# Residue norm of a hybrid attention block: squares summed on GpSimd, norm turned with the values, and products of ones first

### Which function is being tuned?

```python
h = rmsnorm(x, norm1_g)                    # x: 1024 tokens x 1024, float32
aq, ak, av, gq, gk, gv, gr, glr, ga, gb = split(h @ w_in)
attn_out = dilated_attention_mixer(rope(aq), rope(ak), av)   # (window, dilation): (128,1) (512,4) (2048,16)
o_gla = rmsnorm(gla_chunked(gq, gk, gv, log_sigmoid(glr @ w_gate_lr + b_gate) / 16)) * silu(gr)
mix = sigmoid(ga) * (attn_out @ w_branch_a) + sigmoid(gb) * (o_gla @ w_branch_b)
x = x + mix @ w_out
g, u = split(rmsnorm(x) @ w_ffn_in)
x = x + (silu(g) * u) @ w_ffn_down
out = rmsnorm(x)
# rmsnorm(x, g) = x * rsqrt(mean(x * x) + 1e-6) * g
```

### What was edited?

TensorE multiplies ones by ones twelve times (128 x 256 outputs, written to a bank that is overwritten later) before the first keys. ScalarE squares the residue rows right after the last of their roundings, before the fourth weight unit; before, it did so between units of the first values. VectorE's reduction of the squares from eight slabs to one is gone: GpSimd adds eight slabs to two in three adds, and TensorE sums these two in two products, ahead of the second part of the first values. Root, reciprocal and turn move from the linear queries into the first values; the buffer of the sums is dropped.

```diff
--- before.py
+++ after.py
@@ -65,6 +65,7 @@
 AHEAD = 3
 LATE_AHEAD = (2, 4, 5, 6, 7, 8, 8, 8)
 FFN_AHEAD = 4
+WARM_UPS = 12
 MIDDLE_AHEAD = 4
 GLA_AHEAD = 5
 
@@ -238,7 +239,6 @@
 
         x3_raw = sb("x3_raw", 160, [P, KC, SUB])
         sq3 = sb("sq3", 168, [P, KC, SUB])
-        sums3 = sb("sums3", 181, [P, SUB])
         k12 = sb("k12", 160, [P, HEADS, SUB])
         v12 = sb("v12", 164, [P, 2, HALF])
         p12 = sb("p12", 168, [P, HEADS, SUB])
@@ -471,6 +471,13 @@
             pool.dma_start(b_gate, bgate).then_inc(bias_loaded, 16)
             pool.wait_ge(bias_loaded, 16)
             pool.tensor_scalar(neg_b_gate, b_gate, -1.0, None, ALU.mult).then_inc(neg_bias_ready, 1)
+            for t in range(2):
+
+                pool.wait_ge(squared3, t + 1)
+                pool.tensor_tensor(sq3[:, 4 * t:4 * t + 2, :], sq3[:, 4 * t:4 * t + 2, :],
+                                   sq3[:, 4 * t + 2:4 * t + 4, :], ALU.add).then_inc(reduced3, 1)
+            pool.wait_ge(reduced3, 2)
+            pool.tensor_tensor(sq3[:, 0:2, :], sq3[:, 0:2, :], sq3[:, 4:6, :], ALU.add).then_inc(reduced3, 1)
 
             pool.wait_ge(q_roped, 3)
             pool.dma_start(glr_raw[:, :, :], wglr).then_inc(glr_loaded, 16)
@@ -624,6 +631,26 @@
             def residue_tiles(t_hi):
                 return lambda k, t: t_hi[:, t, k, :]
 
+            def warm_up():
+
+                pe.wait_ge(consts_set, 2)
+                for _ in range(WARM_UPS):
+                    pe.matmul(ps[:, 7, 0:2 * P].rearrange("p (a n) -> p a n", a=2), ones[:, :],
+                              ones[:, :].rearrange("p (a n) -> p a n", a=1).to_broadcast([P, 2, P]), start=True, stop=True)
+
+            def sum_squares():
+
+                pe.wait_ge(reduced3, 3)
+                for k in range(2):
+                    mm = pe.matmul(ps[:, 7, 0:SUB], ones[:, :], sq3[:, k, :], start=(k == 0), stop=(k == 1))
+                mm.then_inc(summed3, 1)
+
+            def turn_norms():
+                pe.wait_ge(ident_loaded, 16)
+                pe.wait_ge(rstd3_ready_b, 1)
+                turn([rstd3_b[:, t * P:(t + 1) * P] for t in range(2)],
+                     lambda t: ps[:, 7, SUB + t * P:SUB + (t + 1) * P], turned3)
+
             def first_keys():
 
                 flat = banks(2, HEADS * SUB // HALF)
@@ -643,17 +670,11 @@
                                                stop=(k == KC - 1 and a is w_lo), skip_group_check=True)
                     mm.then_inc(multiplied, 1)
 
+            warm_up()
             first_keys()
-            values("v1", [(4, consts_set, 2), (5, consts_set, 2)], residue_tiles(h3_hi), residue_tiles(h3_lo), {})
-            pe.wait_ge(reduced3, 1)
-            pe.matmul(ps[:, 7, 0:SUB], ones[:, :], sums3[:, :], start=True, stop=True).then_inc(summed3, 1)
-            for j in range(4):
-                token_unit("gq", j, bank(0), h3_hi[:, 1, :, :], h3_lo[:, 1, :, :])
-                if j == 2:
-                    pe.wait_ge(ident_loaded, 16)
-                    pe.wait_ge(rstd3_ready_b, 1)
-                    turn([rstd3_b[:, t * P:(t + 1) * P] for t in range(2)],
-                         lambda t: ps[:, 7, SUB + t * P:SUB + (t + 1) * P], turned3)
+            values("v1", [(4, consts_set, 2), (5, consts_set, 2)], residue_tiles(h3_hi), residue_tiles(h3_lo),
+                   {2: sum_squares, 7: turn_norms})
+            own("gq", 0)
 
             def turn_linear_queries():
                 pe.wait_ge(ident_loaded, 16)
@@ -1110,14 +1131,16 @@
             for k in range(KC):
                 act.wait_ge(x3_loaded[k // 2], 16)
                 act.activation(h3_hi[:, :, k, :], x3_raw[:, k, :].rearrange("p (t n) -> p t n", t=2), ACT.Copy, scale=gain1[:, k:k + 1]).then_inc(h3_rounded, 1)
+                if k == KC - 1:
+                    for t in range(2):
+                        act.activation(sq3[:, 4 * t:4 * t + 4, :], x3_raw[:, 4 * t:4 * t + 4, :], ACT.Square)\
+                            .then_inc(squared3, 1)
                 if k % 2:
                     round_until(k // 2)
-            for t in range(2):
-                round_until(FIRST["v1"] + t)
-                act.activation(sq3[:, 4 * t:4 * t + 4, :], x3_raw[:, 4 * t:4 * t + 4, :], ACT.Square).then_inc(squared3, 1)
-            round_until(LAST["gq"])
+            round_until(FIRST["v1"] + 1)
             act.wait_ge(summed3, 1)
             root_of(rstd3_b[:, :], ps[:, 7, 0:SUB], root3)
+            round_until(LAST["gq"])
             ahead("gq")
             group_done(act, "gq")
             act.wait_ge(rstd3_ready, 1)
@@ -1451,13 +1474,10 @@
                                          ALU.mult, ALU.subtract).then_inc(h3_ready, 1)
                 if k % 2:
                     split_until(k // 2)
-            split_until(LAST["v1"] - 1)
-            dve.wait_ge(squared3, 2)
-            dve.tensor_reduce(sums3[:, :], sq3[:, :, :].rearrange("p k n -> p n k"), AX.X, ALU.add).then_inc(reduced3, 1)
-            split_until(LAST["gq"] - 1)
+            split_until(LAST["v1"] - 2)
             dve.wait_ge(root3, 1)
             dve.reciprocal(rstd3_b[:, :], rstd3_b[:, :]).then_inc(rstd3_ready_b, 1)
-            split_until(LAST["gq"] + 1)
+            split_until(FIRST["gq"] + 1)
             dve.wait_ge(turned3, 1)
             dve.tensor_copy(rstd3_tok, ps[:, 7, SUB:HALF:P]).then_inc(rstd3_ready, 1)
             split_until(LAST["gq"] + 1)
```

### What does the profiler show before the change?

How to read it: one execution, slowest core, us unless ns; L and a number is a source line. 1 busy time by engine, 2 the same in 40 slices (tenths; PEclk the granted TensorE clock), 3 DMA queues, 4 the chain that set the end, 5 groups by cost and what they waited for, 6 DMA issues and landing times.

```text
span 436.7 us, 5893 instructions; the slowest of 8 cores (433.9 to 436.7 us)
## 1 busy us (share of the span) xinstructions
PE 415.9 (95%) x2210; PEld 345.9 (79%) x2210; DVE 338.8 (78%) x454; ACT 285.2 (65%) x400; POOL 17.6 (4%) x36
## 2 busy tenths in 40 slices
PE   2989999999999999999999999999999999999994
PEld 2968998896978778878887798898887788888763
DVE  2579889865559596788957678955999999888795
ACT  4665768648824186366758667547677978776774
POOL 1100000000200000100300002000000000000000
PEclk9999999999999999999999999999999999999999
DMA  7999999995622100104939999987999999999971
GB/s 201 253 337 326 341 292 277 302 328 154 230 86 66 50 6 2 30 2 133 296 68 331 335 318 330 314 248 195 293 324 325 348 317 326 322 341 330 305 283 48
DMA packets 29083, 102.75 MB, mean 235 GB/s; under 512 B 3584, under 2 KB 3712, under 8 KB 29056
## 3 DMA queue, kind: packets, MB, share of 16 engines
q1 hardware_dynamic: 27216, 96.62, 69.7%
q10 hardware_dynamic: 1152, 4.19, 3.0%
q0 software_dynamic: 688, 1.58, 1.3%
HBM read 101.85 MB, written 0.52 MB: 234 GB/s over the span
## 4 chain that ended last, share of the span: by engine, by line
PE 77%; DMA 7%; DVE 7%; ACT 5%; SPq 2%; issue 1%; ACTq 0%
PE ps L595 18%; PE ps L917 8%; PE ps L549 8%; PE ps L551 8%; PE ps L550 8%; DMA raw<-wstream 7%; DVE wbuf L1371 4%; PE ps L572 3%; PE ps L574 3%; PE ps L573 3%; PE ps L930 2%; PE ps L606 2%; PE ps L1006 2%; ACT wbuf L1043 2%; PE ps L1008 2%; PE ps L1007 2%
## 5 line engine op out<-in xcount | busy, mean ns | idle before, releaser
L1371 DVE TENSOR_TENSOR wbuf<-raw,wbuf 128x1024 fp32r<-128x1024 f32 x170 | 203.3, 1235 | 31.1 <-ACT wbuf L1043 30.5
L1043 ACT ACTIVATE wbuf<-raw 128x1024 fp32r<-128x1024 f32 x170 | 171.9, 1055 | 37.3 <-DMA raw<-wstream 29.5
L549 PE MATMUL ps<-wbuf,h_hi 128*128 128x512 f32 x168 | 67.6, 402 | 2.0 <-DVE wbuf L1371 1.6
L551 PE MATMUL ps<-wbuf,h_lo 128*128 128x512 f32 x168 | 65.6, 390 | 0.0
L550 PE MATMUL ps<-wbuf,h_hi 128*128 128x512 f32 x168 | 65.6, 390 | 0.0
L595 PE MATMUL ps<-ht_hi,wbuf 128*128 128x512 f32 (+3 forms) x256 | 60.0, 356 | 0.0
L595 PEld LDWEIGHTS ps<-ht_hi,wbuf 128*128 128x128 f32 x256 | 44.3, 188 | 6.7
L549 PEld LDWEIGHTS ps<-wbuf,h_hi 128*128 128x128 f32 x168 | 31.6, 188 | 12.2 <-DVE wbuf L1371 4.4
L595 PE MATMUL ps<-ht_lo,wbuf 128*128 128x512 f32 (+3 forms) x128 | 37.1, 371 | 0.0
L551 PEld LDWEIGHTS ps<-wbuf,h_lo 128*128 128x128 f32 x168 | 31.5, 188 | 6.9
L550 PEld LDWEIGHTS ps<-wbuf,h_hi 128*128 128x128 f32 x168 | 31.6, 188 | 5.7
(11 more groups left out here) (246 smaller groups left out, 687.2 us busy)
## 6 DMA issues: line engine op xcount, KB each, us to landing
raw<-wstream SPq DMA_DIRECT2D x162, 512.0 KB, 10.7
xt_raw<-xt SPq DMA_DIRECT2D x8, 512.0 KB, 16.3
x_all<-xtok ACTq DMA_DIRECT2D x8, 512.0 KB, 6.5
raw<-xblk SPq DMA_DIRECT2D x8, 512.0 KB, 8.7
x_raw<-x3t SPq DMA_DIRECT2D x4, 256.0 KB, 7.8
x<-xtok SPq DMA_DIRECT2D x1, 512.0 KB, 7.6
gain_sb<-gain SPq DMA_DIRECT2D x1, 512.0 KB, 8.2
gainf_sb<-gainf SPq DMA_DIRECT2D x1, 512.0 KB, 9.7
```

What stands on the lines that cost most here:

```text
L549: pe.matmul(dst, x_hi[:, k, :], w_lo[:, kk, :], start=first, stop=False)
L551: mm = pe.matmul(dst, x_lo[:, k, :], w_hi[:, kk, :], start=False, stop=last)
L1043: act.activation(rounded_or_low[WHI[u]][:, :], raw[RAW[u]][:, :], ACT.Copy).then_inc(rounded, 1)
L1371: dve.tensor_tensor(rounded_or_low[RAW[u]][:, :], raw[RAW[u]][:, :], rounded_or_low[WHI[u]][:, :].bitcast(F32), ALU.subtract).then_inc(spl ...
```

### How long did it take before?

| | before |
|---|---|
| median of 3 runs | 453.48 us (435.82, 453.48, 470.1) |
| profiled execution | 438.49 us, span 436.7 us on the slowest core |
| TensorE (PE) busy | 415.9 us, 95% |
| VectorE (DVE), ScalarE (ACT), GpSimd (POOL) busy | 338.8, 285.2, 17.6 us |
| chain of waits, by engine | PE 77%, DMA 7%, DVE 7%, ACT 5% |
| PE busy from 25.71 to 32.56 us | 5.74 of 6.85 us |
| PE busy from 35.64 to 60 us | all of 24.36 us |
| DMA share from 15 to 50 us | 0.98 to 1.01 |
| eight products of the first keys, from 8.58 and from 20.77 us | 2.08 and 1.12 us |
| granted TensorE clock, all slices | 1.00 of 2.4 GHz |

### What happened to the run time?

Run time went up by 1.1%.

| | before | after |
|---|---|---|
| median of 5 runs | 436.42 us | 441.12 us |
| ratio of times | | 1.0109, 95% interval 1.0091 to 1.0127 |
| profiled execution: time, span of the slowest core | 438.49, 436.7 us | 440.15, 438.3 us |
| first products of the values begin, mean of 8 cores | 22.9 us | 22.6 us |
| linear queries begin, mean of 8 cores | 34.8 us | 39.1 us |

The kernel became 1.1% slower, 4.7 us. (The median of before, 436.42 us, is that of five runs: the three of the table before and two more.) Some executions of any of these kernels, the one before included, are some per cent longer at a lower granted clock, so a time is set only against times of the kernel before at a like clock.

What follows compares the result with a forecast made beforehand. TensorE was taken to set the time from about 36 us: linear queries 1.6 us later, less 0.4 us of norm products, leave 1.1 us at the end. Forecast 454.6 us, range 434 to 467, within 2% at 0.93.

Steps and rivals of the forecast that it cites:

- Slower, and through when the linear queries begin: TensorE reaches the linear queries at 37.2 us, 1.6 us later than before; 1.1 us stays at the end, 0.2%.
- the term of 0.4 us: Linear queries: the norm products that stood there are gone, which gives back 0.4 us of the 1.6 us delay.
- The gain of the ones is lost: Keys: about 1.3 us less TensorE work, lost since the fourth weight block landed only at 17.65 us.
- the stand for GpSimd: First values: GpSimd's three adds end at 27.4 us, TensorE wants them at 25.9 and stands about 1.5 us.
- What follows the sum: Values: two products 0.8, root 0.4, reciprocal 1.75, third split 1.23, then 5.5 us of values and turn.
- The baseline: Start of the linear queries in the kernel before, taken as 35.64 us.
- what the removed reduction had cost: VectorE's sum of the squares, 3.89 us, made the split behind it late; TensorE stood 1.11 us.
- The range: Whole kernel: 434 to 467 us, taken from the level; the three times of before spread from 435.82 to 470.1.
- the level: Time of the kernel before, on which the forecast was set: the median of its first three runs.
- the step of 1.1 us: Whole kernel: the slowdown that stays at the end, 1.1 us or 0.2%.

### Why was the prediction wrong in size?

**The main cause.** The kernel is 4.7 us slower (436.4 to 441.1 us) mainly because TensorE, which bounds it, stands still for GpSimd's sum of the squares. GpSimd waited for a 2 KB gate bias ahead of its adds, began them at 23.2 to 25.1 us though the squares were there at about 19, and ended them at 27.5 to 28.9; TensorE stood 1.45 to 3.41 us, 2.8 in the mean of the cores. With nothing moved but the adds, to a place ahead of that wait, the stand was gone, the linear queries began at 36.9 us instead of 39.1, and the ratio to the kernel before fell from 1.0109 to 1.0048: a little over half of the loss.

**Slower, and through when the linear queries begin: right in kind.** I had them begin 1.6 us later, and 0.4 us of that given back at once, since norm products that had stood among them had moved away: 1.1 us at the end. They begin 4.3 us later in the mean of the cores (34.8 to 39.1). Where the kernel before is at 60 us the delay is 3.6 us. 0.5 us of it went within the linear queries themselves, so the term of 0.4 us was right; at 395 us the delay is still 3.7 us. The mean span of a core over several runs grew by 4.2 us (432.85 to 437.07).

**The gain of the ones is lost: right, for another reason.** The first eight products of the keys took 1.30 us instead of 2.08. I had the gain lost because the fourth weight block lands late. With the ones alone added to the kernel before, the values started 0.7 us earlier all the same (22.7 to 22.0 us on four cores at full clock), so the landing does not hold all of it back. In the changed kernel the squares stand ahead of the rounding of that block and take the gain away: the values start at 22.6 us with the ones and at 22.8 without them, and started at 22.9 in the kernel before. I had put them 1.0 us later, from one core, and on that core they were 0.9 us later.

**The step that failed: the stand for GpSimd, put at 1.5 us and measured at 2.8 (3.1 to 3.4 on four of the cores).** The sum began at 28.3 us in the mean instead of 27.4, and TensorE was ready for it at 25.5 instead of 25.9. I had three adds of 1.2 us from 23.8 us, done at 27.4. On core 1 the bias landed then, but the multiply of the bias took 1.29 us where it had taken 0.22; on cores 2 and 5 two adds took 3.5 us instead of 2.5; on cores 0, 4 and 7 GpSimd went on behind the bias only at 24.3 to 24.6. An add itself was 1.26 us, near the estimate. The Trainium skill, "GPSIMD Engine Reference", 4.1 Engine selection, prefers VectorE for an elementwise add and puts GpSimd at about half its speed for two inputs; the trace agrees, with 1.26 us for 512 columns beside VectorE's 1.23 us for a two-input pass over 1024. I had also read the wait for the bias as a given, when it was the one thing that an order of two statements could move.

**A term that was missing: the clock after the stand.** On five of eight cores the granted clock fell to its lower level, 1.2 GHz, behind the stand, and a product of the values took 0.43 us instead of 0.23 until about 33 us. From the start of the sum's products to the linear queries these cores took 10.96 to 11.28 us, the three others 10.37: 0.6 to 0.9 us. The slowest core counts, and four of these five were the slowest. The Trainium skill, "TensorE: Matmul & The Clock Gate", Part 1, says that the lower rate is the default of the array and activity releases it; the trace agrees, as the clock fell behind the idle time and came back under load.

**What follows the sum was nearly right.** I had 9.8 us from the adds' end to the linear queries (two products, root, reciprocal ahead of the third split, the values, the turn); from the start of the products it was 10.37 us where the clock held. TensorE stood 0.66 us for the third split, behind the 1.75 us reciprocal.

**The baseline, and what the removed reduction had cost.** I read one core of before, on which the linear queries began at 35.66 us; it was among the two latest, and the mean was 34.8. That alone hid 0.8 us of the loss: on that very core the delay was 3.5 us (to 39.2). On that core TensorE had stood 1.11 us for the split behind VectorE's reduction of the squares, and I took this for what the reduction costs. On four of the eight cores it had stood 0.1 us there or not at all, and the mean was under 0.5 us, so there was little to win by taking the reduction away.

**The sum, done again** (means of the cores): the forecast 1.6 us at the linear queries, 0.9 for the later sum, 1.0 behind it (half of it the clock) and 0.8 for the baseline make the measured 4.3 us. The range held the measured time only because I had laid it over the spread of the first three runs; the forecast of 454.6 us lies 13.5 us above the measured 441.1 since the level was the median of those three, and the step of 1.1 us was a quarter of the measured one.

**What the moved adds do not give back** is 2.1 us at the linear queries (36.9 against 34.8; 1.4 us are left at 60 us) and 2.1 us of mean span (434.93 against 432.85). 0.9 us of it is the later start of the values, 23.8 against 22.9: the squares stand ahead of the fourth unit, and GpSimd's adds now run beside VectorE's splits, of which three took 5.12 us instead of about 3.7. 1.2 us is inside the values: the stand of 0.66 us for the third split, one more product for the norm, and the turn, which moved there. That these are the causes is read from the trace; no run takes them away one by one.

**Left open.** Without the ones the changed kernel had a ratio of 1.0058 (1.0028 to 1.0087), and TensorE still stood 2.2 us in the mean, so the ones are not the main cause. The clock fell there on two cores instead of five. Whether the ones have a part in that, and add up to half a per cent, the runs do not settle; nor does a run at full clock show what the place of the squares costs by itself.

### What carries over to other kernels?

Before work is given to an idle engine, read what that engine waits for ahead of it in its own order: here a load of 2 KB, wanted only much later, came to head the chain of waits, and GpSimd's idle time before the change (8.58 us for the bias) tells of it. Price a handover at the latest landing over all cores, not on one core, and what is removed likewise: here the reduction had held TensorE up for 1.1 us on the core that was read and hardly at all on four others. Count that a stand of TensorE of 2 to 3 us can cost again in the clock that follows. A sum that is taken earlier does not help when the engine that was freed, here VectorE, gets the next small piece of the chain (the reciprocal) ahead of the split that TensorE wants.

### What the hardware did that I had not expected

- GpSimd and VectorE held each other up. An add of 512 columns on GpSimd took 1.26 us alone and 2.16 beside VectorE's splits, and three splits took 5.12 us beside it (1.23 each otherwise). Even a multiply of 4 columns, 0.22 us otherwise, took 1.29 us on core 1 of the changed kernel, where a split of 1.23 us had begun 0.02 us ahead of it; on core 2 an add had begun first, and then the split took 1.95 us. The Trainium skill, "SBUF — State Buffer", SBUF: two separate sides, describes the port pair that the two share as an exclusive lock, held for a whole instruction; the numbers here fit that, also in that the one that starts second pays.
- The clock after a stand isn't a matter of the stand's length alone: in one and the same execution a core that stood 2.30 us fell to the lower level, and one that stood 2.86 us did not.
